# Order of solve copies, level mask and state shape in the recurrence of a hybrid decoder trunk

### What is the reference?

```python
def rwkv7_step(state, inp):
    r, w, k, v, kk, a = inp
    sa = jnp.einsum('bhij,bhj->bhi', state, -kk)
    state = state * w[:, :, None, :] + sa[..., None] * (kk * a)[:, :, None, :] + v[..., None] * k[:, :, None, :]
    y = jnp.einsum('bhij,bhj->bhi', state, r)
    return state, y
...
    y = ((y - mean) * lax.rsqrt(var + GN_EPS)).reshape(B, S, RWKV_WIDTH)
    y = y.astype(p.dtype) * gn_w + gn_b
    bonus = jnp.sum(rh * kh * r_k, -1, keepdims=True) * vh
    y = (y + bonus.reshape(B, S, RWKV_WIDTH)) * g
```

### What does the change do?

- In the solve and the state update, copies out of PSUM are no longer preceded by weight splits up to NS blocks ahead (`more=-NS`); the splits follow them.
- X is computed from the unmasked matrix, and the level mask is multiplied in as X is copied; the masks come in the transposed sense (`lower`), made once by TensorE transposes of a table that is loaded into hT.
- The state is 128x64 per pair of heads (`[P, 4, 64]`), and its products are quadrants of 64x64; decay is one multiplication by a column.
- The output of the recurrence is split into y1 (from the state, copied by ScalarE) and y2 (within the chunk, added by VectorE), and y2 is issued once for both chunks of a tile.
- Bonus, bias and gate are folded into two terms by VectorE in the side steps, and applied by VectorE after the group norm; Pool has none of this arithmetic. The side step stands ahead of the eviction of Z.
- In the attention scores the two maps' products are interleaved, and in layer 0 ScalarE's copy of v and squares of mem move from before the solve into its levels.

```diff
-        state = sb("state", [P, 4, P])
-        keep = sb("keep", [P, 4, P])
+        state = sb("state", [P, 4, HD])
...
+                if l == 0:
+                    transposes(("lower", 0), [hT[:, i * P:(i + 1) * P] for i in range(4)])
+                    transposes(("lower", 1), [hT[:, 4 * P:5 * P]])
...
-                        pe.wait_ge(c_ready, 5 * (TT * l + t) + lv + 1)
...
-                                    last = pe.matmul(halves(o, b2), Cm[cs, lv, h, :], half_cols(Tm[cs, h, :], b2, 0), start=True, stop=True)
+                                    last = pe.matmul(halves(o, b2), mats[cs, h, 0, :], half_cols(Tm[cs, h, :], b2, 0), start=True, stop=True)
...
-                        bank = open_work(("sa", l, t, p))
-                        for b in range(4):
-                            last = pe.matmul(bank[tk, b * P:(b + 1) * P], aiT[:, b, tk], state[:, b, :], start=True, stop=True)
...
-                        for h in range(8):
-                            hs = slice(h * HD, (h + 1) * HD)
-                            pe.matmul(ybank[tk, hs], mats[tk, h, 3, :], pv[tk, t, 2 * RW + h * HD:2 * RW + (h + 1) * HD],
-                                      start=False, stop=False, skip_group_check=True)
-                            last = pe.matmul(ybank[tk, hs], mats[tk, h, 1, :], SA[tk, hs], start=False, stop=(h == 7), skip_group_check=True)
-                        B.filled(last, ("y", l, t, p))
+                        for name, of in (("sa", aiT), ("y1", arT[:, :, 1, :])):
+                            banks = [open_work((name, l, t, p, par)) for par in range(2)]
+                            for b in range(4):
+                                for par in range(2):
+                                    r = side_of(par)
+                                    last = pe.matmul(banks[par][tk, b * HD:(b + 1) * HD], of[r, b, tk], state[r, b, :], start=True, stop=True)
...
+                        add_to_state(nb(ENC)[tk, t, :], pv[tk, t, 2 * RW:3 * RW], True)
+                        for par in range(2):
+                            B.wait_evacuated(pe, ("sa", l, t, p, par))
+                        B.filled(add_to_state(nb(B_)[tk, t, :], SA[tk, :], False), ("s", l, t, p))
...
+                    banks = [open_work(("y2", l, t, c)) for c in range(2)]
+                    for h in range(8):
+                        hs = slice(h * HD, (h + 1) * HD)
+                        for c in range(2):
+                            cs = side_of(c)
+                            pe.matmul(banks[c][cs, hs], mats[cs, h, 3, :], pv[cs, t, 2 * RW + h * HD:2 * RW + (h + 1) * HD],
+                                      start=(h == 0), stop=False, skip_group_check=True)
+                        for c in range(2):
+                            cs = side_of(c)
+                            last = pe.matmul(banks[c][cs, hs], mats[cs, h, 1, :], SA[cs, hs], start=False, stop=(h == 7), skip_group_check=True)
...
-                    for lv in range(5):
-                        m = M("lvl")[:, lv:lv + 1, :]
-                        pool.tensor_tensor(Cm[:, lv, :, :] if lv < 4 else C4, mats[:, :, 0, :], bc(m, 8, CH), MUL).then_inc(c_ready, 1)
...
-                        copy(hT[:, 512:1024], ("TT", l, t, lv))
+                        copy(hT[:, 512:1024], ("TT", l, t, lv), more=-NS)
+                        ahead(("TT", l, t, lv), -1)
...
+                def gate_fold():
+
+                    add, gate_v = nb(A_), nb(G_)
+                    tt(add.rearrange("p t (n c) -> p t n c", c=HD), v_v.rearrange("p t (n c) -> p t n c", c=HD), bc(sm[:, 16:32].rearrange("p (t n) -> p t n", t=TT).unsqueeze(3), TT, RH, HD), MUL)
...
+                    tt(add, add, bc(V("gn_b").unsqueeze(1), TT, RW), ADD)
...
+                    tt(add, add, gate_v, MUL)
...
+                    tt(gate_v, gate_v, bc(V("gn_w").unsqueeze(1), TT, RW), MUL)
+
+                def gated(t):
...
+                    y = nb(EC)[:, t, :]
+                    tt(y, y, nb(G_)[:, t, :], MUL)
+                    ins = dve.tensor_tensor(hNv[:, t, 0:RW], y, nb(A_)[:, t, :], ADD)
...
+                extra = chain(qk_norm(), gate_fold())
+
+                def side_step(t):
+                    if next(extra, "end") == "end" and t:
+                        next(gn_steps[0], None)
...
-                            ahead(name)
+                            ahead(name, -NS)
                             bank = B.wait_filled(dve, name)
-                            B.release(dve.tensor_copy(Xm[:, c, :, 0:w], bank[:, 0:4 * w].rearrange("p (b t) -> p b t", b=4)), name)
+                            of, to = (m.rearrange("p (b n k) -> p b n k" if i == 0 else "p b (n k) -> p b n k", b=4, k=min(b2, w) if lv < 4 else w)
+                                      for i, m in enumerate((bank[:, 0:4 * w], Xm[:, c, :, 0:w])))
+                            B.release(dve.tensor_tensor(to, of, bc(below.unsqueeze(1), 4, *below.shape[1:]), MUL), name)
...
-                        ahead((z, l, t, lv, 0), -1)
+                        ahead(("X", l, t, lv, 1), -1)
+                        side_step(t)
                         for par in range(2):
                             name = (z, l, t, lv, par)
+                            ahead(name, -NS)
...
-                        evac(state[:, :, :], ("s", l, t, p), four, state[:, :, :], ADD)
...
-                        dve.tensor_tensor(state[:, :, :], state[:, :, :], keep[:, :, :], MUL).then_inc(state_ready, 1)
+                        evac(state[:, :, :], ("s", l, t, p), by_pair, state[:, :, :], ADD, -NS)
...
+                        dve.tensor_tensor(state[:, :, :], state[:, :, :], bc(wts, 4, HD), MUL).then_inc(state_ready, 1)
```

More of the change, by code:

```diff
@@ L3 @@
 from contextlib import ExitStack
+from itertools import chain
 import math
@@ L52 @@
 _at = 0
-for _n, _w in (("ident", P), ("mask_in", 2 * P), ("lvl", 5 * P), ("neg1", P), ("tri", P), ("tri_s", P),
-               ("causal", 384), ("bd", P), ("last", 2), ("ones", P), ("utri", P), ("iota", P), ("freq", 8)):
+for _n, _w in (("ident", P), ("mask_in", 2 * P), ("neg1", P), ("lvl", 5 * P), ("tri", P), ("tri_s", P),
+               ("causal", 384), ("last", 2), ("ones", P), ("utri", P), ("iota", P), ("freq", 8)):
     CST[_n] = (_at, _w)
@@ L57 @@
 NCST = _at
-MASKS = slice(0, CST["tri"][0])
+MASKS = slice(0, CST["lvl"][0])
+LEVELS = slice(CST["lvl"][0], CST["tri"][0])
 NMASK = MASKS.stop // P
@@ L124, in decoder_trunk @@
         router_w = sb("router_w", [P, KD, NE])
-        cst = sb("cst", [P, P + NCST - MASKS.stop])
+        cst = sb("cst", [P, P + NCST - LEVELS.stop])
         masks = sb("masks", [P, NMASK, CH])
+        lower = sb("lower", [P, 5, CH])
         proj = sb("proj", [P, TT * (RC + VR)])
@@ L150, in C @@
             if a:
-                a -= MASKS.stop - P
+                a -= LEVELS.stop - P
             return cst[:, a:a + w]
@@ L171, in halves, with by_head, by_pair @@
             return m.rearrange("p (n b) -> p n b", b=b)
+        def by_head(m, par):
+            return m.rearrange("p (b r d) -> p b r d", r=2, d=HD)[:, :, par, :]
+        def by_pair(m):
+            return m[:, 0:256].rearrange("p (b d) -> p b d", b=4)
         QUADS = [(0, 0), (1, 1), (0, 1), (1, 0)]
@@ new lines, in _, with add_to_state @@
+                        bank = open_work(("s", l, t, p))
+                        def add_to_state(rows_, values, first):
+                            for b in range(4):
+                                for par in range(2):
+                                    hs = slice((2 * b + par) * HD, (2 * b + par + 1) * HD)
+                                    last = pe.matmul(bank[side_of(par), b * HD:(b + 1) * HD], rows_[:, hs], values[:, hs],
+                                                     start=first and b == 0, stop=not first and b == 3, skip_group_check=True)
+                            return last
@@ L771, in diff_scores @@
                 def diff_scores(h):
+                    banks = [open_work(("ds", l, h, m)) for m in range(2)]
                     for m in range(2):
[L773 to L776, removed]
+                        r = side_of(m)
+                        pe.matmul(banks[m][:, 0:128], qT[r, h, 0:128], kTd[r, h, 0:128], start=True, stop=True)
+                    for m in range(2):
+                        r = side_of(m)
+                        B.filled(pe.matmul(banks[m][:, 128:384], qT[r, h, 128:256], kTd[r, h, :], start=True, stop=True), ("ds", l, h, m))
                 diff_scores(0)
@@ L1357, in _ @@
                     copy(kT, ("kT", l, t))
-                    if l == 0 and t == 0:
-                        act.activation(v_first[:, :, :], pv[:, :, 2 * RW:3 * RW], ACT.Copy).then_inc(v_kept, 1)
-                        act.wait_ge(mem_in_s, 16)
-                        for mt in range(TT):
-                            if mt:
-                                act.wait_ge(msq_done, mt)
```

(108 more changed lines are left out.)

45 lines of the change are left out of this document (13 added, 32 removed).

### What does the profiler show before the change?

One profiled execution on the slowest core, in us unless ns is written; L12 is line 12 of the kernel. 1 busy time (PEld: TensorE's weight loads), 2 busy tenths in 40 slices (PEclk: granted clock), 3 DMA queues, 4 the chain that ended last, 5 costly groups with the idle time before them and its releaser, 6 DMA issues.

```text
span 2011.0 us, 31751 instructions
## 1 busy us (share of the span) xinstructions
PE 1850.7 (92%) x10552; PEld 1511.3 (75%) x10552; DVE 1564.6 (78%) x2134; ACT 1241.2 (62%) x1680; POOL 116.6 (6%) x138
## 2 busy tenths in 40 slices
PE   6968879899998886888899999999999999999998
PEld 5656667688876665776778888888888888888886
DVE  5864577565566864676599999999999999899996
ACT  4643265355555432444388877788787878878775
POOL 2011110000011011200120000000000000000000
PEclk9988799999999988899899999999999999999999
DMA  8521035266645411143499999999999999999993
GB/s 245 183 96 43 22 125 184 74 190 188 187 143 177 157 43 54 33 134 107 157 332 384 331 361 357 354 366 337 371 348 357 347 363 365 344 362 354 355 371 133
DMA packets 224510, 474.43 MB, mean 236 GB/s; under 512 B 17304, under 2 KB 42024, under 8 KB 223872
## 3 DMA queue, kind: packets, MB, share of 16 engines
q1 hardware_dynamic: 219952, 458.19, 64.7%
q0 software_dynamic: 3472, 13.65, 2.2%
q10 hardware_dynamic: 960, 1.10, 0.2%
HBM read 468.15 MB, written 1.05 MB: 233 GB/s over the span
## 4 chain that ended last, share of the span: by engine, by line
PE 79%; DVE 13%; ACT 4%; issue 2%; DMA 2%; POOL 0%; DVEq 0%; ACTq 0%; POOLq 0%
PE psum L443 22%; PE psum L445 22%; PE psum L444 22%; DVE w_lo L404 4%; PE psum L467 2%; PE psum L959 2%; ACT w_hi L391 2%; PE psum L1006 1%; DMA SH<-proj 1%; DVE SH L1563 1%; PE psum L850 1%; DVE st L1540 1%; PE psum L694 1%; DVE NB L1534 1%; ACT hN L1260 1%
## 5 line engine op out<-in xcount | busy, mean ns | idle before, releaser
L443 PE MATMUL psum<-w_hi,h_hi 128*128 128x512 f32 (+1 forms) x1776 | 715.6, 403 | 33.5 <-DVE w_lo L404 31.5
L444 PE MATMUL psum<-w_lo,h_hi 128*128 128x512 f32 (+1 forms) x1776 | 700.6, 394 | 0.0
L445 PE MATMUL psum<-w_hi,h_lo 128*128 128x512 f32 (+1 forms) x1776 | 700.4, 394 | 0.0
L443 PEld LDWEIGHTS psum<-w_hi,h_hi 128*128 128x128 f32 x1776 | 340.4, 192 | 117.1 <-DVE w_lo L404 28.3
L445 PEld LDWEIGHTS psum<-w_hi,h_lo 128*128 128x128 f32 x1776 | 340.3, 192 | 73.7
L444 PEld LDWEIGHTS psum<-w_lo,h_hi 128*128 128x128 f32 x1776 | 341.3, 192 | 67.7 <-issue 0.7
L391 ACT ACTIVATE w_hi<-ring,col 128x512 fp32r<-128x512 f32 (+1 forms) x296 | 193.0, 704 | 216.0 <-PE psum L445 206.5
L404 DVE SCALAR_TENSOR_TENSOR w_lo<-ring,col,w_hi 128x512 fp32r<-128x512 f32 (+1 forms) x296 | 216.5, 778 | 140.0 <-ACT w_hi L391 137.7
L420 DVE TENSOR_TENSOR w_lo<-ring,w_hi 128x1024 fp32r<-128x1024 f32 x144 | 172.4, 1221 | 7.6 <-ACT w_hi L416 3.2
L416 ACT ACTIVATE w_hi<-ring 128x1024 fp32r<-128x1024 f32 x144 | 151.9, 1060 | 41.0 <-PE psum L445 41.0
L420 DVE TENSOR_TENSOR w_lo<-dproj,w_hi 128x1024 fp32r<-128x1024 f32 x120 | 145.9, 1223 | 17.3 <-ACT w_hi L416 13.7
(11 more groups left out here) (319 smaller groups left out, 2334.6 us busy)
## 6 DMA issues: line engine op xcount, KB each, us to landing
ring<-in_expert_w_gu SPq DMA_DIRECT2D x128, 512.0 KB, 5.4
SH<-in_expert_w_gu SPq DMA_DIRECT2D x120, 512.0 KB, 5.9
proj<-in_expert_w_gu SPq DMA_DIRECT2D x104, 512.0 KB, 6.1
dproj<-in_expert_w_gu SPq DMA_DIRECT2D x72, 512.0 KB, 6.0
dproj<-in_expert_w_down SPq DMA_DIRECT2D x72, 512.0 KB, 5.1
ring<-in_expert_w_down SPq DMA_DIRECT2D x64, 512.0 KB, 5.0
ring<-in_in_proj SPq DMA_DIRECT2D x48, 512.0 KB, 4.5
ring<-in_dense_w_gu SPq DMA_DIRECT2D x88, 256.0 KB, 3.1
```

Of the source, the lines that this page charges most:

```text
L443: pe.matmul(o, h[0], w[0], start=start, stop=False, skip_group_check=True)
L444: pe.matmul(o, h[0], w[1], start=False, stop=False, skip_group_check=True)
L445: return pe.matmul(o, h[1], w[0], start=False, stop=stop, skip_group_check=True)
```

### How fast was the old version?

| | before |
|---|---|
| median of 3 runs | 2007.73 us (2006.72 to 2014.37) |
| the profiled execution, its time and its span | 2012.85 us, span 2011.0 us |
| busy: TensorE (PE), VectorE (DVE), ScalarE (ACT), Pool | 1850.7, 1564.6, 1241.2, 116.6 us |
| mean granted TensorE clock | 0.959 |
| recurrence and attention, layer 0: 95 to 275 us, PE busy | 140.4 of 180 us |
| recurrence and attention, layer 1: 680 to 880 us, PE busy | 153.9 of 200 us |

### Did it help?

Faster: a run takes 1.6% less time than it did.

| | before | after |
|---|---|---|
| median | 2007.22 us (2005.98 to 2014.37, 4 runs) | 1975.97 us (1973.01 to 1977.36, 4 runs) |
| ratio to before | 1 | 0.9835, 95% interval 0.9809 to 0.9861 |
| profiled span | 2011.0 us | 1974.0 us |
| PE busy, PE idle (span less busy) | 1850.7, 160.3 us | 1822.0, 152.0 us |
| DVE busy, Pool busy | 1564.6, 116.6 us | 1568.0, 54.3 us |

The account below looks back on a forecast made before the run. TensorE was taken to bound the kernel as a whole, with a chain of small products and evictions in the recurrence. The terms 20 + 5 + 7 - 9 gave 23 us less: 1985 us, range 1964 to 2008.

Parts of the forecast that it names:

- Copies ahead of splits give 20 us: Triangular solve: copies of X before weight splits save one 1.4 us split at each of 14 or so waits: 20 us.
- Taking the masks from Pool brings nothing by itself: Solve: moving level masks off Pool gains nothing, as X products waited only 0.2 us for it.
- State passes give 5 us: Recurrence state: passes fall from 512 to 256 elements a partition, two in each of eight chunks, about 5 us less.
- Output products give 7 us: Recurrence output products, with both halves of rows side by side instead of one at a time, take 7 us less.
- VectorE loses 9 us: Gate products and group-norm steps crowded out of the solve land in or just ahead of attention: 9 us, both layers.
- The way to the other side: Solve: side steps ahead of Z eviction and late splits cost 20 levels about 1.5 us each, 2020 us; slower had 0.13.

### Why was the prediction right in the direction, and where its steps missed?

The forecast was 1985 us, 23 us less; measured were 1975.97 us, 31 us less, inside the range. The sum came out near because terms that were too large and terms that were left out offset one another, which is in part luck.

The main cause of the 31 us is the shape of the state and output products: states of 128x64 with products in quadrants of 64x64, and output products joined, which means issued alternately for both chunks of a tile. With the order changed and Pool's masks and gate gone, but states of 128x128 and outputs by chunk as before, the kernel had a ratio of 0.9943; quadrant states and joined outputs take it to 0.9835, which is 21.7 of 33 us (give or take 6). In the traces TensorE's busy time goes from 1839.9 to 1822.0 us between the two, and the state stretches from 71.4 to 55.1 us, though the granted clock there is no higher (1.00 in the first tiles of both, 0.79 and 0.63 after in the second tiles, where it was 0.95 and 0.93). Of the two, the states are the larger part: with the old order and outputs by half they and what goes with them gave 14.5 us (0.9975 to 0.9903). The other 11.4 us (8 to 15) are the new order together with Pool's silence, and neither gives that alone: the order alone gave a ratio of 1.0016, Pool's masks and gate gone alone 0.9975. Two small parts of the change, the interleaved score products and ScalarE's moved copies, go with these 11.4 us and were not isolated. By stretches the second part looks larger than by the ratios: preparation and solve lost 26.9 us in the change's trace. How the gain splits is therefore known to some 6 us, not better.

Step by step:

- **Copies ahead of splits give 20 us.** The mechanism is there: the Z products' waits for X fell from 37.7 to 5.8 us. But 19.9 us of it came back as waits behind the eviction of Z, 8.1 to 28.0 us, and the solves lost 16.0 us. As a reason by itself the step fails: with the order alone the kernel took 2015.39 us against 2011.62 us before on that chip, since the time saved in the solves came back in later stretches. Where Pool's masks and gate were gone too, the order gave 6.4 us (0.9975 to 0.9943).
- **Taking the masks from Pool brings nothing by itself.** This step missed. It looked at who waits for Pool (0.2 us) and not at what Pool's work does to its neighbour. With twenty mask products put back that nothing reads, the changed kernel lost 10.0 us (give or take 7); two weight splits beside them took 3.30 us instead of 1.42. About half of what the preparations lost there is a lower granted clock, 0.67 instead of 1.00 in the worst of them, and that this follows from Pool's work is not shown. The trace of before had the sign, two splits of 3.09 us beside a Pool mask and the decay block:

```profile
773.83 1.31 POOL L1213 TENSOR_TENSOR NB<-SH,masks 128x512 f32<-128x512 f32 x1
...
774.04 3.09 DVE L404 SCALAR_TENSOR_TENSOR w_lo<-ring,col,w_hi 128x512 fp32r<-128x512 f32 x2 [3.81 <-ACT w_hi L391]
...
775.07 1.51 POOL L1221 TENSOR_TENSOR keep<-cst,st 128x512 f32<-128x512 f32 x1
```

  The Trainium skill's "SBUF — State Buffer", section "SBUF: two separate sides", says that the port pair which VectorE and GpSimd share is an exclusive lock: of a GpSimd instruction that reads SBUF and a VectorE instruction with two SBUF inputs, the one that starts first holds it to its end. The trace agrees on which instructions suffer: the splits and an addition with two SBUF operands (0.69 to 1.12 us) were stretched, an eviction with one operand in PSUM (0.88 us both times) was not.
- **State passes give 5 us.** The passes came out so: 692 to 425 ns in sixteen passes is 4.3 us. But the states' products were left out: TensorE's time on them fell from 34.1 to 21.7 us, more than the passes gave.
- **Output products give 7 us.** The size was right, and it pays only in company: TensorE's time on them fell from 16.6 to 10.5 us, and would be 9.0 had all tiles run at the clock of 1.00; issued by half again they cost the changed kernel 9.4 us (give or take 9), but joining them in the kernel before gave a ratio of 0.9990.
- **VectorE loses 9 us.** Too large. The attention stretches grew by 2.9 us in all. VectorE took on the gate and was yet busy only 3.4 us more over the whole kernel. The end of Pool's company accounts for at least part of that: the twenty mask products put back raised VectorE's busy time from 1568.0 to 1572.8 us.
- **Left out: the preparation.** These stretches lost 10.9 us. Their waits for mask evictions were in the trace, 15.1 us, and fell to 6.9 us. But 6.0 of the 10.9 us are TensorE's same products at a granted clock of 1.00 in all four, where three had 0.74 to 0.86; no step of the prediction speaks of the clock.
- **The way to the other side** named the side steps, VectorE's work for the attention, ahead of the Z eviction, at 1.5 us a level. (Twenty such levels are 30 us, which against 23 us of gain makes about 2015 us and not 2020.) That cost is real: with the side steps put back behind the eviction the kernel took 1967.99 us, 10.8 us less by the ratios (give or take 9), and the waits behind Z fell from 28.0 to 9.8 us. It was about a third of the feared size, and outweighed; without it the change would have been better.

### What carries over to other kernels?

An engine that nobody waits for can still be dear: look in the timeline for the same instruction with and without its neighbour at work, here 1.42 and 3.30 us. A wait taken out of a chain is worth what the next step doesn't hand back, so after each reordering read the wait one step on before counting the gain. Small products on opposite halves of the partitions are paired best in the order of issue: 64 of them took 2.25 us with the halves alternating and 3.76 us one half after the other. Before two rows of busy time are added, see whether they overlap: the two kinds of output products had 15.7 and 15.3 us by row, and 16.6 us together.

### What did the runs show of the hardware that was not expected?

A VectorE split of 0.71 us with two SBUF operands took 1.65 us, half of the pair's 3.30, beside Pool's products of 1.45 us on average: 0.94 us more each, two thirds of one such product. 64x64 products on opposite halves of the partitions overlap more when they are issued alternately than when one half is issued after the other: 64 took 2.25 and 3.76 us, both at a granted clock of 1.00, though a single one lasted 218 to 219 ns in the median in both. The granted clock of the first layer's recurrence was 0.79 before (106 to 243 us) and 0.86 after (107 to 220 us), in the second layer 0.86 and 0.85. Inside these stretches it moved more: the same 144 products of a preparation kept TensorE busy 7.3 us at a clock of 1.00, 8.8 us at 0.86 and 10.1 us at 0.74.
